# Weight products over 640 tokens: two runs of 320 columns, or a run of 512 and a run of 128

## The chip, the cores and the metric

The kernel runs on one core of one Trainium2 chip. The metric is the device time of one execution in microseconds. Before the change it is 3470.63 us (median of two runs, 3469.88 and 3471.38).

## What is computed

One streaming step of a trunk of two layers over 640 tokens: 512 prompt tokens and 8 running streams of 16. Each layer is a half-weighted SwiGLU feed-forward, a mixer (gated linear attention in the first layer, gated DeltaNet in the second) and a second feed-forward, each followed by a layer norm. Cut to what matters:

```python
def swiglu_ffn(x, w_gu, w_d):
    gate, up = jnp.split(x @ w_gu, 2, axis=-1)
    return (jax.nn.silu(gate) * up) @ w_d

for i in range(DEPTH):
    x = layer_norm(ALPHA * x + 0.5 * swiglu_ffn(x, ffn1_w_gu[i], ffn1_w_d[i]), ...)
    y, s = gla_mixer(x, ...) if i % 2 == 0 else gdn_mixer(x, ...)   # x @ w_in, a chunked recurrence, o @ w_o
    x = layer_norm(ALPHA * x + y, ...)
    x = layer_norm(ALPHA * x + 0.5 * swiglu_ffn(x, ffn2_w_gu[i], ffn2_w_d[i]), ...)
```

All data is float32. The model width is 1024, the hidden width of the feed-forward 2816.

## The kernel before

Activations are kept transposed: 128 features on the partitions, 640 tokens along the free axis (`TOK`), eight such tiles for the width of 1024. Every weight matrix is cut into chunks of 128 output features by up to 1024 input features; there are 368 chunks (`N_CHUNKS`), streamed in the order of use through two buffers, even chunks in one and odd ones in the other (`par`).

A float32 product is made of three fp32r products. ACT copies each chunk into fp32r (`wh`, line 228), POOL subtracts to get the rest (`wl`, line 260), and the activations are split into `xh` and `xl`, or `hh` and `hl` for hidden values, in the same way. SP issues the loads of the chunks.

TensorE takes a chunk as eight (or seven) tiles of 128 input features. For each of them it runs hi x hi, hi x lo and lo x hi over the 640 tokens and accumulates in PSUM, in `gem`, whose shape [128, 2, 2, 512] gives each parity two banks. A matmul can write one bank, so the 640 tokens take two matmuls with the same weights; `HALF` is 320, and each of them writes the first 320 columns of a bank. `pe_tile` (line 210) does this in the feed-forward stages and the output projections. `pe_tile_parts` (line 508) does it for the first pair of chunks of each stage and for the input projections of the mixers, where a few tiles at a time are put between the f32 matmuls of the recurrences, which write `msc`. That order is written out by hand as `parts(a, b)`.

While TensorE fills one parity, the other is read: by ACT (`Silu`, line 306, and copies in the mixers, lines 719, 750, 753, 1256 to 1258, 1313) and DVE (line 327 for gate times up, line 355 for the sum into the residual). They read it as two stretches of 320 through `slot(par)`, and `halves` gives the SBUF side the same shape. Then TensorE may write this parity again (`evacuated`). In the DeltaNet mixer `conv_in` copies a tile into a buffer with room for the convolution's history, in three copies: 320 and 192 columns of the prompt, and the 128 of the streams.

A layer norm (`pe_ln`, `act_ln`, `dve_ln`, `pool_ln`) stands between the stages. The first products of the next stage wait for its tiles of `xh` and `xl` one by one.

Of the kernel before, what the change touches and what calls it, by code (L numbers as in the profile page):

```python
# [31 lines left out]
TOK = SEQ + STREAMS * SLEN  # L32
TT = TOK // P
HALF = TOK // 2
PT = SEQ // P
DEPTH = 2
D_FF = 2816
# [59 lines left out]
def build(nc, wstream, x_in, consts, ln_cols, w_a1, w_a2, b_a, norm_cols, w_ab, a_dt, conv_w, hist_in,  # L97
          gla_s, gdn_s, y_out, gla_p_out, gdn_p_out, hist_out, gla_s_out, gdn_s_out):
    with ExitStack() as ctx:
# [19 lines left out]
        newh = sb("newh", [P, GDN_KH, 4 * (STREAMS + 1) * HIST])  # L119
        work = sb("work", [P, 16384])  # L120
        gem = ctx.enter_context(nc.psum_tensor("gem", [P, 2, 2, 512], F32))
        msc = ctx.enter_context(nc.psum_tensor("msc", [P, 4, 512], F32))

        def view(at, *shape):
# [74 lines left out]
        def pe_tile(pe, T, par, kts, rh, rl, before=None):  # L199

            if not (isinstance(T, int) and T < 2):
                pe.wait_ge(evacuated[par].sem, evacuated[par].at(half(T) - 1))
            pe.wait_ge(lo_ready.sem, lo_ready.at(T))
            for k in range(kts):
                if before:
                    before(k)
                w_hi, w_lo = wh[:, par, k * P:(k + 1) * P], wl[:, par, k * P:(k + 1) * P]
                for n, (w, r) in enumerate(((w_hi, rh), (w_hi, rl), (w_lo, rh))):
                    for s in range(2):
                        mm = pe.matmul(gem[:, par, s, 0:HALF], w, r[:, k, s * HALF:(s + 1) * HALF],  # L210
                                       start=(k == 0 and n == 0), stop=(k == kts - 1 and n == 2))
            mm.then_inc(tile_done.sem, tile_done.by)

        def slot(par):
            return gem[:, par, :, 0:HALF]

        def halves(ap):
            return ap.rearrange("p (s n) -> p s n", s=2)
# [79 lines left out]
        def act_ffn(act, occ):  # L298
            for g, n, f0, b_up, b_down in ffn_parts(occ):
                def up(i):  # L300
                    T = tile(b_up, 2, i, 0)
                    act.wait_ge(tile_done.sem, tile_done.at(T))
                    act_split(act, T, 0)
                    if not (isinstance(T, int) and T < 2):
                        act.wait_ge(evacuated[1].sem, evacuated[1].at(half(T) - 1))
                    act.activation(halves(gate), slot(0), ACT.Silu).then_inc(evacuated[0].sem, evacuated[0].by)
                    act_split(act, tile(b_up, 2, i, 1), 1)
                loop(act, n, up, peel_first=(occ == 0 and g == 0))
                last = g == len(GROUPS) - 1

                def down(i):
                    for par in range(2):
                        T = tile(b_down, 2, i, par)
                        act_split(act, T, par)
                        if last:
                            act_square(act, ("ffn", occ), T, par, i)
                loop(act, KT // 2, down, peel_first=last, peel_last=(b_down + KT == N_CHUNKS))

        def dve_ffn(dve, occ):
            for g, n, f0, b_up, b_down in ffn_parts(occ):  # L320
                def up(i):
                    T = tile(b_up, 2, i, 1)
                    dve.wait_ge(evacuated[0].sem, evacuated[0].at(half(T)))
                    dve.wait_ge(tile_done.sem, tile_done.at(T))
                    if not (isinstance(i, int) and f0 + i < 1):
                        dve.wait_ge(hid_lo.sem, hid_lo.at(f0 + i - 1))
                    dve.tensor_tensor(halves(hid), halves(gate), slot(1), ALU.mult)\  # L327
                       .then_inc(evacuated[1].sem, 1)
                    dve.wait_ge(evacuated[1].sem, evacuated[1].at(half(T)))
                    dve.tensor_copy(hh[:, i, :], hid).then_inc(hid_hi.sem, 1)  # L330
                    dve.wait_ge(hid_hi.sem, hid_hi.at(f0 + i))
                    dve.tensor_tensor(hl[:, i, :], hid, hh[:, i, :].bitcast(F32), ALU.subtract)\  # L332
                       .then_inc(hid_lo.sem, 1)
                loop(dve, n, up, peel_first=(occ == 0 and g == 0))
                dve_down(dve, ("ffn", occ), b_down, 2.0 * ALPHA if g == 0 else 1.0,
                         stats=g == len(GROUPS) - 1)
# [12 lines left out]
        def dve_down(dve, ph, b_down, scale, stats):  # L349
            def body(i):  # L350
                for par in range(2):
                    T = tile(b_down, 2, i, par)
                    xt = x[:, i * 2 + par, :]
                    dve.wait_ge(tile_done.sem, tile_done.at(T))
                    dve.scalar_tensor_tensor(out=halves(xt), in0=halves(xt), scalar=scale, in1=slot(par),  # L355
                                             op0=ALU.mult, op1=ALU.add).then_inc(evacuated[par].sem, 1)
                    if not stats:
                        continue
                    k = i * 2 + (KT * LN_OF[ph] + par)
                    dve.wait_ge(evacuated[par].sem, evacuated[par].at(half(T)))  # L360
                    if isinstance(i, int) and i * 2 + par == 0:
                        dve.tensor_copy(zsum, xt).then_inc(sum_ready.sem, sum_ready.by)
                        dve.wait_ge(sq_ready.sem, sq_ready.at(k))
                        dve.tensor_copy(zsqs, zsq).then_inc(sum_ready.sem, sum_ready.by)
                    else:
                        dve.wait_ge(sum_ready.sem, sum_ready.at(k - 1, 1))
                        dve.tensor_tensor(zsum, zsum, xt, ALU.add).then_inc(sum_ready.sem, sum_ready.by)
                        dve.wait_ge(sq_ready.sem, sq_ready.at(k))
                        dve.tensor_tensor(zsqs, zsqs, zsq, ALU.add).then_inc(sum_ready.sem, sum_ready.by)
            loop(dve, KT // 2, body, peel_first=stats)  # L370
# [125 lines left out]
        def pe_tile_parts(pe, T, par, parts, need=None):  # L496

            if parts[0] == 0:
                if not (isinstance(T, int) and T < 2):
                    pe.wait_ge(evacuated[par].sem, evacuated[par].at(half(T) - 1))  # L500
                pe.wait_ge(lo_ready.sem, lo_ready.at(T))
            for k in parts:
                w_hi, w_lo = wh[:, par, col(k)], wl[:, par, col(k)]
                for n, (w, r) in enumerate(((w_hi, xh), (w_lo, xh), (w_hi, xl))):
                    if need and n != 1:
                        need(k, n // 2)
                    for s in range(2):
                        mm = pe.matmul(gem[:, par, s, 0:HALF], w, r[:, k, s * HALF:(s + 1) * HALF],  # L508
                                       start=(k == 0 and n == 0), stop=(k == KT - 1 and n == 2))
            if parts[-1] == KT - 1:  # L510
                mm.then_inc(tile_done.sem, tile_done.by)
# [202 lines left out]
        def act_gla(act, occ):  # L714
            b = base["gla", 0]

            def copy_in(T, par, j):
                act.wait_ge(tile_done.sem, tile_done.at(T))
                act.copy(halves(a_in[j]), slot(par)).then_inc(evacuated[par].sem, evacuated[par].by)
                act_split(act, T, par)  # L720
            copy_in(b, 0, 0)
            act.wait_ge(gla["rank_mm"].sem, gla["rank_mm"].at(0))
# [16 lines left out]
            def body(i, last=False):  # L739
                h = i  # L740

                def tile_out(n):
# [4 lines left out]
                    T = gla_tile(i, j)  # L747
                    act.wait_ge(tile_done.sem, tile_done.at(T))
                    if j >= 4:
                        act.activation(halves(a_z[j - 4]), slot(par), ACT.Silu).then_inc(evacuated[par].sem, evacuated[par].by)  # L750
                    else:

                        act.copy(halves(a_in[j]), slot(par)).then_inc(evacuated[par].sem, evacuated[par].by)
                    act_split(act, T, par)
                act.dma_start(a_sin.rearrange("p s d n -> p s (d n)"), gla_s[h]).then_inc(a_sld.sem, a_sld.by)
                act.wait_ge(gla["v_mm"].sem, gla["v_mm"].at(h, 0))
# [491 lines left out]
        def act_gdn(act, occ):  # L1248
            b = base["gdn", 0]

            def conv_in(T, par, tilenum, first):

                act.wait_ge(tile_done.sem, tile_done.at(T))
                if not first:
                    act.wait_ge(conv_done.sem, conv_done.at(tilenum - 1))
                act.copy(d_xp[:, HIST:HIST + HALF], gem[:, par, 0, 0:HALF])
                act.copy(d_xp[:, HIST + HALF:XS0], gem[:, par, 1, 0:SEQ - HALF])
                act.copy(d_xp[:, XS0:XPW].rearrange("p (s n) -> p s n", s=STREAMS)[:, :, HIST:],
                                gem[:, par, 1, SEQ - HALF:HALF].rearrange("p (s n) -> p s n", s=STREAMS))\
                   .then_inc(evacuated[par].sem, evacuated[par].by)  # L1260
                act_split(act, T, par)

# [32 lines left out]
            def body(hf, i, last=False):  # L1295
# [8 lines left out]
                def tile_out(j):  # L1304
# [5 lines left out]
                        return  # L1310
                    act.wait_ge(tile_done.sem, tile_done.at(T))
                    act.wait_ge(gdn["att"].sem, gdn["att"].at(s, 1))
                    act.activation(halves(d_z[j - 4]), slot(j % 2), ACT.Silu).then_inc(evacuated[j % 2].sem, evacuated[j % 2].by)
                    act_split(act, T, j % 2)
                for j in range(2):
                    act.wait_ge(gdn["qk_mm"].sem, gdn["qk_mm"].at(s, j))
# [531 lines left out]
```

## Time and profile before

| | |
|---|---|
| median of two runs | 3470.63 us |
| span of the profiled execution | 3467.9 us |
| mean granted TensorE clock | 0.966 |
| TensorE matmuls | 22,028, busy 3303.3 us |
| TensorE weight loads | 22,028, busy 3169.6 us |
| VectorE (DVE) busy | 1445.2 us |
| ScalarE (ACT) busy | 1041.7 us |
| GpSimd (POOL) busy | 1010.5 us |
| moved by DMA | 228.15 MB |

A matmul's record spans more than its turn on the array, since matmuls are pipelined: its start against the next start tells the pace, its duration does not. The same holds for weight loads. The granted clock of 1.00 is 2.4 GHz and 0.50 is 1.2 GHz; a mean between them is a stretch with both.

### The profile page before, as it was taken

To read this page: it belongs to the slowest core of one execution; us is meant where nothing else is said; L and a number is where in the kernel's file an instruction comes from. 1 tells how busy PE (TensorE), PEld (TensorE's weight loads), DVE (VectorE), ACT (ScalarE), POOL (GpSimd) and SP (SyncE) were. 2 spreads that over 40 slices of the span, in tenths; PEclk is the share of its full clock that TensorE was granted. 3 is DMA by queue.
4 is the path that set the end of the run, shared out by engine and by line. 5 is a ranking of instruction groups with operands and counts; after the bars stand their busy time and mean duration, and the time that the engine had idled before them with its cause. 6 is when DMAs were issued, how large, how long until landed. Compare 5 with 4: busy or idle time off the path is not lost.

```text
span 3467.9 us, 56147 instructions
## 1 busy us (share of the span) xinstructions
PE 3303.3 (95%) x22028; PEld 3169.6 (91%) x22028; DVE 1445.2 (42%) x1873; ACT 1041.7 (30%) x1766; POOL 1010.5 (29%) x412
## 2 busy tenths in 40 slices
PE   8999999998899999999998999999999979899997
PEld 8999987877899999999998889889988979899997
DVE  3221361344521225322236566665466656422225
ACT  2111134232431112421113443343343333421112
POOL 3333341121433334433334110112211102433332
PEclk9999998999999999999998899999999989999998
DMA  3222211121122222122221110112111102122222
GB/s 129 73 75 82 73 61 55 62 79 65 55 79 73 79 78 79 55 76 76 79 74 60 31 57 30 56 44 68 46 54 55 37 26 75 55 73 78 79 73 78
DMA packets 61018, 228.15 MB, mean 66 GB/s; under 512 B 7169, under 2 KB 9089, under 8 KB 57618
## 3 DMA queue, kind: packets, MB, share of 16 engines
q1 hardware_dynamic: 55762, 200.40, 18.5%
q10 hardware_dynamic: 5184, 26.74, 2.0%
q8 instruction: 51, 0.84, 0.1%
q14 instruction: 21, 0.17, 0.0%
HBM read 209.89 MB, written 17.22 MB: 65 GB/s over the span
## 4 chain that ended last, share of the span: by engine, by line
PE 87%; DVE 6%; issue 4%; ACT 2%; POOL 1%; DVEq 0%; ACTq 0%; POOLq 0%
PE gem L210 57%; PE gem L508 12%; PE msc L1134 3%; PE msc L1111 3%; PE msc L1126 1%; PE msc L493 1%; POOL xl L458 1%; PE msc L1171 1%; PE msc L400 1%; PE msc L652 1%; PE msc L1184 1%; PE msc L660 1%; PE msc L1192 1%; PE msc L1082 1%; PE msc L671 1%
## 5 line engine op out<-in xcount | busy, mean ns | idle before, releaser
L260 POOL TENSOR_TENSOR wl<-raw,wh 128x1024 fp32r<-128x1024 f32 x368 | 947.4, 2575 | 2359.1 <-ACT wh L228 2358.9
L228 ACT CAST wh<-raw 128x1024 fp32r<-128x1024 f32 x368 | 386.7, 1051 | 1424.1 <-PE gem L210 1402.6
L210 PE MATMUL gem<-xh,wh 128*128 128x320 f32 x2688 | 612.8, 309 | 4.6 <-POOL wl L260 4.6
L210 PE MATMUL gem<-xl,wh 128*128 128x320 f32 x2688 | 612.6, 309 | 0.0
L210 PE MATMUL gem<-xh,wl 128*128 128x320 f32 x2688 | 612.3, 309 | 0.0
L210 PEld LDWEIGHTS gem<-xh,wh 128*128 128x128 f32 x2688 | 449.2, 188 | 5.7 <-POOL wl L260 5.7
L210 PEld LDWEIGHTS gem<-xh,wl 128*128 128x128 f32 x2688 | 449.5, 188 | 0.0
L210 PEld LDWEIGHTS gem<-xl,wh 128*128 128x128 f32 x2688 | 449.3, 188 | 0.0
L327 DVE TENSOR_TENSOR work<-work,gem 128x640 f32<-128x640 f32 x88 | 72.3, 821 | 879.4 <-PE gem L210 843.2
L210 PE MATMUL gem<-hh,wh 128*128 128x320 f32 x1792 | 409.1, 309 | 1.8 <-DVE hl L896 1.8
L210 PE MATMUL gem<-hh,wl 128*128 128x320 f32 x1792 | 408.4, 309 | 0.0
L210 PE MATMUL gem<-hl,wh 128*128 128x320 f32 x1792 | 408.3, 309 | 0.0
L508 PE MATMUL gem<-xh,wh 128*128 128x320 f32 x1280 | 335.3, 345 | 21.7 <-ACT xh L411 10.1
L508 PE MATMUL gem<-xl,wh 128*128 128x320 f32 x1280 | 304.9, 321 | 7.2 <-POOL xl L458 7.1
L508 PE MATMUL gem<-xh,wl 128*128 128x320 f32 x1280 | 305.0, 321 | 0.0
L210 PEld LDWEIGHTS gem<-hh,wh 128*128 128x128 f32 x1792 | 299.8, 188 | 2.4 <-DVE hl L896 2.4
L210 PEld LDWEIGHTS gem<-hl,wh 128*128 128x128 f32 x1792 | 299.8, 188 | 0.0
L210 PEld LDWEIGHTS gem<-hh,wl 128*128 128x128 f32 x1792 | 299.5, 188 | 0.0
L355 DVE SCALAR_TENSOR_TENSOR x<-x,gem 128x640 f32 (+1 forms) x120 | 98.6, 822 | 480.0 <-PE gem L210 480.0
L508 PEld LDWEIGHTS gem<-xh,wh 128*128 128x128 f32 x1280 | 220.9, 201 | 46.4 <-issue 34.7
L332 DVE TENSOR_TENSOR hl<-work,hh 128x640 f32 (+1 forms) x88 | 242.7, 2758 | 10.7
L508 PEld LDWEIGHTS gem<-xl,wh 128*128 128x128 f32 x1280 | 226.1, 199 | 9.2 <-POOL xl L458 9.2
(242 smaller groups left out, 3535.0 us busy)
## 6 DMA issues: line engine op xcount, KB each, us to landing
raw<-wstream SPq DMA_DIRECT2D x368, 512.0 KB, 3.5
work<-gdn_s ACTq DMA_DIRECT2D x8, 1024.0 KB, 4.9
gdn_s_out<-work ACTq DMA_DIRECT2D x8, 1024.0 KB, 4.4
work<-gla_s ACTq DMA_DIRECT2D x4, 1024.0 KB, 5.3
gla_s_out<-work ACTq DMA_DIRECT2D x4, 1024.0 KB, 3.9
x<-x_in SPq DMA_DIRECT2D x2, 1280.0 KB, 8.3
y_out<-x SPq DMA_DIRECT2D x8, 320.0 KB, 2.2
gdn_p_out<-work ACTq DMA_DIRECT2D x8, 128.0 KB, 4.5
```

The source lines that it names most:

```text
L210: mm = pe.matmul(gem[:, par, s, 0:HALF], w, r[:, k, s * HALF:(s + 1) * HALF], start=(k == 0 and n == 0), stop=(k == kts - 1 and n == 2))
L228: act.copy(wh[:, par, :], raw[:, par, :]).then_inc(hi_ready.sem, hi_ready.by)
L260: pool.tensor_tensor(wl[:, par, :], raw[:, par, :], wh[:, par, :].bitcast(F32), ALU.subtract)\
L327: dve.tensor_tensor(halves(hid), halves(gate), slot(1), ALU.mult)\
L332: dve.tensor_tensor(hl[:, i, :], hid, hh[:, i, :].bitcast(F32), ALU.subtract)\
L355: dve.scalar_tensor_tensor(out=halves(xt), in0=halves(xt), scalar=scale, in1=slot(par), op0=ALU.mult, op1=ALU.add).then_inc(evacuated[par] ...
L400: mm = pe.matmul(msc[:, b + s, 0:HALF], ones, flat[:, s * HALF:(s + 1) * HALF], start=True, stop=True)
L458: pool.tensor_tensor(xl[:, k, :], x[:, k, :], xh[:, k, :].bitcast(F32), ALU.subtract)\
L493: mm = pe.transpose(out[:, col(t)], src[:, col(t)], ident)
L508: mm = pe.matmul(gem[:, par, s, 0:HALF], w, r[:, k, s * HALF:(s + 1) * HALF], start=(k == 0 and n == 0), stop=(k == KT - 1 and n == 2))
L1111: mm = pe.matmul(msc[:, bank, col(k)], d_M[:, u, :], d_T[:, u, :], start=True, stop=True)
L1134: mm = pe.matmul(msc[:, bank, col(k)], d_P[:, u, :], d_U[:, u, :], start=True, stop=True)
```

## The change

The 640 columns are cut at 512 in place of 320. `acc` is a flat view of `gem`, in which one parity's two banks are 1024 columns in a row; tokens 0 to 511 fill the first bank, tokens 512 to 639 the first 128 columns of the second. The number of matmuls, their order, weights and sums stay. The readers take one stretch of 640 columns in place of two of 320, and `conv_in` copies the 512 prompt columns at once. The waits are the same.

```diff
+RUNS = ((0, SEQ), (SEQ, TOK))
...
+        acc = gem[:].rearrange("p a s n -> p a (s n)")
...
-                    for s in range(2):
-                        mm = pe.matmul(gem[:, par, s, 0:HALF], w, r[:, k, s * HALF:(s + 1) * HALF],
+                    for lo, hi in RUNS:
+                        mm = pe.matmul(acc[:, par, lo:hi], w, r[:, k, lo:hi],
                                        start=(k == 0 and n == 0), stop=(k == kts - 1 and n == 2))
...
         def slot(par):
-            return gem[:, par, :, 0:HALF]
+            return acc[:, par, 0:TOK]
...
-                    act.activation(halves(gate), slot(0), ACT.Silu).then_inc(evacuated[0].sem, evacuated[0].by)
+                    act.activation(gate, slot(0), ACT.Silu).then_inc(evacuated[0].sem, evacuated[0].by)
...
-                    dve.scalar_tensor_tensor(out=halves(xt), in0=halves(xt), scalar=scale, in1=slot(par),
+                    dve.scalar_tensor_tensor(out=xt, in0=xt, scalar=scale, in1=slot(par),
                                              op0=ALU.mult, op1=ALU.add).then_inc(evacuated[par].sem, 1)
...
-                act.copy(d_xp[:, HIST:HIST + HALF], gem[:, par, 0, 0:HALF])
-                act.copy(d_xp[:, HIST + HALF:XS0], gem[:, par, 1, 0:SEQ - HALF])
+                act.copy(d_xp[:, HIST:XS0], acc[:, par, 0:SEQ])
                 act.copy(d_xp[:, XS0:XPW].rearrange("p (s n) -> p s n", s=STREAMS)[:, :, HIST:],
-                                gem[:, par, 1, SEQ - HALF:HALF].rearrange("p (s n) -> p s n", s=STREAMS))\
+                                acc[:, par, SEQ:TOK].rearrange("p (s n) -> p s n", s=STREAMS))\
                    .then_inc(evacuated[par].sem, evacuated[par].by)
```

The same edit of the loop over runs stands in `pe_tile_parts`, and the other readers of `slot` lose their `halves` in the same way.

## Rows read from the trace of the kernel before

**Rows 1.** The page, busy us (share of the span) and instructions of each engine.

```profile
PE 3303.3 (95%) x22028; PEld 3169.6 (91%) x22028; DVE 1445.2 (42%) x1873; ACT 1041.7 (30%) x1766; POOL 1010.5 (29%) x412
```

**Rows 2.** The page, chain that ended last: shares by engine, then by line.

```profile
PE 87%; DVE 6%; issue 4%; ACT 2%; POOL 1%; DVEq 0%; ACTq 0%; POOLq 0%
PE gem L210 57%; PE gem L508 12%; PE msc L1134 3%; PE msc L1111 3%; PE msc L1126 1%; PE msc L493 1%; POOL xl L458 1%; PE msc L1171 1%; PE msc L400 1%; PE msc L652 1%; PE msc L1184 1%; PE msc L660 1%; PE msc L1192 1%; PE msc L1082 1%; PE msc L671 1%
```

**Rows 3.** Windows, TensorE alone: stretch, us, busy (matmuls), clock, DMA share, GB/s.

```profile
30.00:470.00 440.00, 440.00 (x3002) 1.00 0.25 78
```

**Rows 4.** Windows, the mixers: us; PE, PEld, DVE, ACT, POOL busy (x); clock, DMA, GB/s.

```profile
480.00:800.00 320.00, 301.96 (x1663) 251.58 (x1663) 105.60 (x142) 120.31 (x179) 71.80 (x32) 0.91 0.19 63
1865.00:2400.00 535.00, 498.17 (x3455) 469.01 (x3455) 341.27 (x607) 224.19 (x556) 91.22 (x37) 0.94 0.13 43
2400.00:2900.00 500.00, 464.05 (x3291) 434.85 (x3290) 288.93 (x521) 184.59 (x479) 72.94 (x28) 0.97 0.14 48
```

**Rows 5.** Groups by line: one of each three alike; busy us, mean ns of a record, idle before.

```profile
L210 PE MATMUL gem<-xh,wh 128*128 128x320 f32 x2688 | 612.8, 309 | 4.6 <-POOL wl L260 4.6
L210 PE MATMUL gem<-hh,wh 128*128 128x320 f32 x1792 | 409.1, 309 | 1.8 <-DVE hl L896 1.8
L508 PE MATMUL gem<-xh,wl 128*128 128x320 f32 x1280 | 305.0, 321 | 0.0
```

**Rows 6.** Timeline, a feed-forward stage: start us, us covered, engine, line, count.

```profile
302.00 0.46 PE L210 MATMUL gem<-hh,wl 128*128 128x320 f32 x2
302.15 0.34 PEld L210 LDWEIGHTS gem<-hh,wh 128*128 128x128 f32 x2
302.29 0.31 PE L210 MATMUL gem<-hh,wh 128*128 128x320 f32 x1
```

**Rows 7.** Timeline, line 508 at the start of the first mixer, 1.2 GHz.

```profile
497.67 0.73 PE L508 MATMUL gem<-xh,wh 128*128 128x320 f32 x2
498.21 0.73 PE L508 MATMUL gem<-xh,wl 128*128 128x320 f32 x2
```

**Rows 8.** Timeline: f32 matmuls and loads of the mixers; windows for their clock.

```profile
2044.81 1.45 PE L1216 MATMUL msc<-work 128*128 128x512 f32 x3
...
2025.75 1.39 PE L1171 MATMUL msc<-work 128*128 128x32 f32 x11
...
2025.84 1.20 PEld L1171 LDWEIGHTS msc<-work 128*128 128x128 f32 x10
...
608.00 3.75 PEld L671 LDWEIGHTS msc<-work 128*128 128x128 f32 x17
...
2025.75:2027.10 1.35, 1.35 (x14) 1.00 0.21 85
608.10:611.80 3.70, 3.70 (x19) 0.50 0.00 0
```

**Rows 9.** Timeline: loads of fp32r weights after a short matmul, and after idle time.

```profile
612.05 0.33 PEld L671 LDWEIGHTS msc<-work 128*128 128x128 f32 x1
612.27 0.55 PEld L508 LDWEIGHTS gem<-xh,wh 128*128 128x128 f32 x2
...
28.49 0.30 PEld L210 LDWEIGHTS gem<-xh,wh 128*128 128x128 f32 x2 [0.46 <-POOL wl L260]
```

**Rows 10.** Waits of TensorE: line, releaser, us in total, times, longest us.

```profile
PE msc L493 <- DVE work L1618: 19.5, 6, 3.9
...
PE gem L508 <- ACT xh L411: 10.1, 5, 2.0
...
PE msc L1126 <- DVE work L1563: 9.0, 25, 0.6
```

**Rows 11.** Groups by line, ACT: copies out of PSUM; busy us, mean ns, idle before.

```profile
L1346 ACT COPY work<-msc 128x512 f32<-128x512 f32 x80 | 47.1, 588 | 170.9 <-PE msc L1126 170.9
...
L1256 ACT COPY work<-gem 128x320 f32<-128x320 f32 x32 | 13.5, 423 | 69.0 <-PE gem L508 69.0
...
L1257 ACT COPY work<-gem 128x192 f32<-128x192 f32 x32 | 10.4, 326 | 0.0
...
L753 ACT COPY work<-gem 128x640 f32<-128x640 f32 x12 | 8.3, 692 | 33.7 <-PE gem L508 33.7
...
L757 ACT COPY work<-msc 128x640 f32<-128x640 f32 x4 | 2.8, 693 | 27.8 <-PE msc L493 27.8
```

More of the change, by code:

```diff
@@ L326, in up @@
                         dve.wait_ge(hid_lo.sem, hid_lo.at(f0 + i - 1))
-                    dve.tensor_tensor(halves(hid), halves(gate), slot(1), ALU.mult)\
+                    dve.tensor_tensor(hid, gate, slot(1), ALU.mult)\
                        .then_inc(evacuated[1].sem, 1)
@@ L506, in pe_tile_parts @@
                         need(k, n // 2)
-                    for s in range(2):
-                        mm = pe.matmul(gem[:, par, s, 0:HALF], w, r[:, k, s * HALF:(s + 1) * HALF],
+                    for lo, hi in RUNS:
+                        mm = pe.matmul(acc[:, par, lo:hi], w, r[:, k, lo:hi],
                                        start=(k == 0 and n == 0), stop=(k == KT - 1 and n == 2))
@@ L718, in copy_in @@
                 act.wait_ge(tile_done.sem, tile_done.at(T))
-                act.copy(halves(a_in[j]), slot(par)).then_inc(evacuated[par].sem, evacuated[par].by)
+                act.copy(a_in[j], slot(par)).then_inc(evacuated[par].sem, evacuated[par].by)
                 act_split(act, T, par)
@@ L749, in tile_out @@
                     if j >= 4:
-                        act.activation(halves(a_z[j - 4]), slot(par), ACT.Silu).then_inc(evacuated[par].sem, evacuated[par].by)
+                        act.activation(a_z[j - 4], slot(par), ACT.Silu).then_inc(evacuated[par].sem, evacuated[par].by)
                     else:
-                        act.copy(halves(a_in[j]), slot(par)).then_inc(evacuated[par].sem, evacuated[par].by)
+                        act.copy(a_in[j], slot(par)).then_inc(evacuated[par].sem, evacuated[par].by)
                     act_split(act, T, par)
@@ L1312, in tile_out @@
                     act.wait_ge(gdn["att"].sem, gdn["att"].at(s, 1))
-                    act.activation(halves(d_z[j - 4]), slot(j % 2), ACT.Silu).then_inc(evacuated[j % 2].sem, evacuated[j % 2].by)
+                    act.activation(d_z[j - 4], slot(j % 2), ACT.Silu).then_inc(evacuated[j % 2].sem, evacuated[j % 2].by)
                     act_split(act, T, j % 2)
```

## The prediction

> **What bounds the kernel now.** I read the page first: TensorE is busy for 95% of a span of 3467.9 us, the next engine for 42% [rows 1]. The chain that ended last agrees: 87% of it is TensorE, 57% the products of line 210 and 12% those of line 508 [rows 2]. Those two lines are the weight products that the change rewrites. In a feed-forward stage nothing else is on the path: 440 us hold 3,002 matmuls of line 210 without a gap, at a granted clock of 1.00 (2.4 GHz), 440 / 3002 = 146.6 ns each [rows 3]. In the mixers (line 508 between matmuls on `msc`) TensorE is still busy for 301.96 of 320, 498.17 of 535 and 464.05 of 500 us, at a mean clock of 0.91 to 0.97 [rows 4]. So the price of one run, times the number of runs, is the question.
>
> How many: line 210 has 3 x 2688 + 3 x 1792 = 13,440 runs and line 508 has 3 x 1280 = 3,840, all 320 wide [rows 5]. In pairs (one product over 640 tokens) that is 6,720 and 1,920. Each run has a weight load of its own, though both runs of a pair use the same weights: the loads are as many as the matmuls [rows 1].
>
> **What one run is made of.** The timeline shows the order: matmuls at 302.00 and 302.29 are two apart, a load begins at 302.15, beside the start of a matmul, and the loads follow at the pace of the matmuls [rows 6]. So the weights of run n+1 are loaded while run n streams, and the load doesn't begin earlier than run n does. A run therefore lasts as long as the longer of two things, its own streaming and the load of the next weights. The question is how long a load takes when nothing longer covers it, since 128 columns stream for only 128 / 2.4 = 53 ns.
>
> Streaming first. At the clock of 1.2 GHz the pairs of line 508 start 0.54 us apart (497.67 and 498.21), some 267 ns a run, which is 320 / 1.2: one column a clock, with nothing added [rows 7]. At 2.4 GHz that would be 133.3 ns, and 146.6 is paid: 13.3 ns more. So the 13.3 ns show at 2.4 GHz alone. They could be a fixed price of a run or a slower flow (10% per column); no row here has an fp32r run of another width. The f32 matmuls that take two clocks a column give a lower bound: three of 512 columns end 1.45 us after the first began, (1.45 - 0.59) / 2 = 430 ns, of which half is 215 ns for 512 columns at one clock each, with 2 ns of surplus [rows 8].
>
> The load next. Line 1171's f32 matmuls have 32 columns (27 ns at two clocks each), and yet its ten loads, 0.19 us long each, cover 1.20 us: (1.20 - 0.19) / 9 = 112 ns apart, at clock 1.00. Line 671's have 16 columns, and 17 loads of 0.33 us cover 3.75 us at clock 0.50: (3.75 - 0.33) / 16 = 214 ns [rows 8]. That is the pace of the loads: about 107 ns and some 5 ns more at 2.4 GHz, twice that at 1.2 GHz.
>
> Those loads are f32 ones and ours are fp32r. Two rows tell that ours are as long. Where the first fp32r product comes right behind a matmul of 16 columns at the slow clock, the loads stand at 612.05 (line 671), 612.27 and 612.27 + 0.55 - 0.33 = 612.49 (line 508): 0.22 us apart [rows 9]. After an idle stretch at the full clock, the second fp32r load starts 0.30 - 0.19 = 0.11 us after the first [rows 9]. So the weights of an fp32r run need some 112 ns, which 320 columns cover (146.6) and 128 columns don't (53).
>
> **The change part by part.**
>
> Each pair: two runs of 320 columns, 2 x 146.6 = 293.2 ns, become one of 512 and one of 128. The run of 512 is 213.3 + 13.3 = 226.7 ns if the surplus is fixed, 512 x 146.6 / 320 = 234.6 if it goes with the columns, 215 at least. I take the middle of the first two, 230.6, since no row favours one. The run of 128 is held by the load of the next run's weights: 112 ns, by the row nearest to it (line 1171), or 112 + 13.3 = 125.3 if the surplus comes on top. The pair is 230.6 + 112 = 342.6 ns: **+49.4 ns**. Its bounds are 215 + 112 = 327 (+33.8) and 234.6 + 125.3 = 359.9 (+66.7). At 1.2 GHz the pair goes from 2 x 267 = 534 to 427 + 214 = 641: +107.
>
> The Trainium skill ("TensorE: Matmul & The Clock Gate", section "LDWEIGHTS (loading the stationary operand)") has a load at its columns over 1.2 GHz, 107 ns for 128 whatever the rows are. By that figure alone the pair would be 230.6 + 107 = 338 ns; the row says 112, and the sum goes by the row. The page says it of the wall clock, while here the pace doubled to 214 ns as the granted clock halved.
>
> Line 210: 6,720 pairs x 49.4 ns = +332 us. Everything stays covered there: the splits (ACT 228, POOL 260) and DMAs have more time per chunk than before, and the reads of `gem` by the other parity overlap TensorE as they did.
>
> Line 508: 1,920 x 49.4 = 95 us. Mean clocks of 0.91, 0.94 and 0.97 mean that 18, 12 and 6% of these stages ran at 1.2 GHz [rows 4]; a run there takes about twice as long, so I put 8% of the pairs (154) there, at 107 - 49.4 = 57.6 more: +9. Together 104 us. Part of that falls into time in which TensorE would have waited: in the mixers for DVE and, at each stage's start, for the norm; the larger waits are 19.5, 10.1 and 9.0 us [rows 10]. A wait behind a longer run shrinks only if its cause runs beside that run; I take 25 us off, between 0 and 45. Net +79.
>
> The reads of `gem` in one stretch of 640 in place of two of 320: ACT's copies from `gem` took 692 ns (line 753), those from one stretch of `msc` 693 (line 757) [rows 11]; nothing. In `conv_in` two copies (423 and 326 ns) become one of 512 columns, 588 by line 1346 [rows 11]: 161 ns x 32 = 5 us less for ACT, an engine busy for 30%. It is hidden behind the products of the other parity, and I count nothing.
>
> Sum: 332 + 79 = +411 us on the profiled 3467.9, which is 2.7 below the median of 3470.6: 3467.9 + 411 + 2.7 = **3882 us**.
>
> With the lower bounds: 6,720 x 33.8 = 227, 1,920 x 33.8 + 9 - 45 = 29: 3727. With the upper: 448 + 128 + 9 = 585: 4056.
>
> **The rivals.**
>
> *Not slower: the load hides after all.* If loads of fp32r weights could run further ahead than one matmul, or were short behind short runs, a pair would cost its columns and two surpluses however they are split: 293.2 ns, and the time would stay at 3471 us. For it: the surplus is nil at 1.2 GHz, so something besides columns is in play, and no fp32r run of 128 columns is in the trace. Against it: rows 8 and 9; even f32 loads behind 27 ns of streaming come no closer than 112. It decides where a load takes under 53 + 13 = 66 ns. The Trainium skill ("TensorE: Matmul & The Clock Gate", section "Back-to-back issue gap") gives N / 2.4 + 2.5 ns for an isolated stream of matmuls: 2 x 135.8 = 271.7 for the pair before and 215.8 + 55.8 = 271.7 after, no change; the trace's 146.6 is already above its 135.8. Chance 0.07.
>
> *Faster.* The surplus of 13.3 ns is paid once per load in contention and not by the long run, and the short run hides its load: 215 + 66 = 281 ns, -12 a pair, 8,640 x 12 = 104 us less, 3367. It needs the same short load, against the same rows. Chance 0.02.
>
> *The floor is higher.* If 146.6 ns is itself the pace of an fp32r load with its run, and 320 columns only sit on it, the run of 128 stays at 146.6: 215 + 146.6 = 361.6 (+68.4), 6,720 x 68.4 = 460, 1,920 x 68.4 + 9 - 25 = 115, in all 4046. For it: the surplus. Against it: the first fp32r loads stood 0.11 us apart [rows 9]. Chance 0.07.
>
> *The clock falls.* With streaming broken up by loads, the granted clock of the feed-forward stages could go from 1.00 to 0.50: a pair of 641, 6,720 x 348 = 2.3 ms more. The load-bound stretch of line 1171 kept 1.00 [rows 8]. Chance 0.02.
>
> **How the numbers follow.** The forecast has 0.82, the cases above 0.07, 0.02, 0.07 and 0.02. The forecast's bounds are 3727 and 4056, and the higher floor at 4046 lies within, so 3725 to 4060 holds nearly all of 0.89; what it leaves out is below 2 in 10, and the bounds of the unknown prices make it no narrower. About 2% (69 us) is what a measurement can tell from no change. Faster by more: 0.02. Within 2%: 0.07. Slower: 0.91.
>
> **What would show it.** Right: in 440 us of a feed-forward stage about 440 / 342.6 x 2 = 2,570 matmuls in place of 3,002; starts that alternate, some 112 ns after a run of 128 and 227 to 235 after a run of 512; a clock still at 1.00 there; line 210's share of the chain up. The step from 512 settles whether the surplus is fixed. Wrong: steps of 55 to 67 ns after the short run (the load was hidden), 147 (the floor), a clock of 0.50, or mixers that grow by much less or more than 79 us.

## The result and the profile after

| | before | after |
|---|---|---|
| median of two runs, us | 3470.63 | 3827.36 (3821.92 to 3832.80) |
| ratio to before | | 1.1027, 95% interval 1.1006 to 1.1047 |
| span of the profiled execution, us | 3467.9 | 3831.0 |
| mean granted TensorE clock | 0.966 | 0.969 |

The change costs 357 us. The forecast was 3882 us, between 3725 and 4060.

The page after: busy us, share of the span and instructions of each engine, and the chain that ended last by engine and by line (lines 210 and 508 are 212 and 510 now).

```profile
PE 3693.8 (96%) x22028; PEld 3209.8 (84%) x22028; DVE 1428.0 (37%) x1873; ACT 1041.4 (27%) x1734; POOL 1004.5 (26%) x412
...
PE 92%; DVE 3%; ACT 2%; issue 2%; POOL 1%; ACTq 0%; DVEq 0%; POOLq 0%
PE gem L212 60%; PE gem L510 15%; PE msc L1136 3%; PE msc L1113 3%; PE msc L1128 1%; PE msc L1173 1%; PE msc L495 1%; PE msc L402 1%; PE msc L1218 1%; PE msc L673 1%; PE msc L654 1%; PE msc L1186 0%; PE msc L662 0%; PE msc L1084 0%; POOL xl L460 0%
```

As many matmuls and loads as before [rows 1], and a larger part of a longer span for them [rows 2]. The same stretch of the first feed-forward as in [rows 3], as a window (us; PE, PEld, DVE, ACT, POOL busy; clock; DMA share; GB/s):

```profile
30.00:470.00 440.00, 440.00 (x2590) 387.07 (x2589) 95.28 (x76) 68.88 (x74) 135.97 (x55) 1.00 0.22 67
```

At the same clock 2,590 matmuls fit where 3,002 did. A pair takes 440 / 2590 x 2 = 340 ns in place of 293. The weight loads leave 53 of the 440 us free; before, they were under way in all 440. The timeline shows where the time stands:

```profile
302.03 0.30 PEld L212 LDWEIGHTS gem<-xl,wh 128*128 128x128 f32 x2
302.09 0.50 PE L212 MATMUL gem<-xl,wh 128*128 128x512 f32 x2
302.37 0.30 PEld L212 LDWEIGHTS gem<-xh,wl 128*128 128x128 f32 x2
302.43 0.50 PE L212 MATMUL gem<-xh,wl 128*128 128x512 f32 x2
```

Two readings are possible, and the two kinds of record disagree. By the loads: one begins at 302.03, the next 0.30 - 0.19 = 0.11 us later, the third at 302.37. Steps of 0.11 and 0.23 us: the run of 128 lasts 0.11, the run of 512 lasts 0.23. By the matmuls: the run of 128 starts at 302.37 (the group of two ends at 302.59 and the record of a run of 128 lasts 0.22), and the next run of 512 starts at 302.43, only 0.06 us later. Taken at its word that says the short run costs just its streaming and the wide run 0.28. The forecast had named steps of 55 to 67 ns after the short run as a sign that it was wrong. So the cause was still to be shown.

### The profile page after: what moved, and what is told of

It reads as the page before. It is cut to its first block, busy times and chain, and to the rows that moved or that the text cites. A ratio compares the mean times of both kernels' runs of the same rounds, so it can differ in the third digit from the quotient of the medians.

```text
span 3831.0 us, 56115 instructions
## 1 busy us (share of the span) xinstructions
PE 3693.8 (96%) x22028; PEld 3209.8 (84%) x22028; DVE 1428.0 (37%) x1873; ACT 1041.4 (27%) x1734; POOL 1004.5 (26%) x412
## 4 chain that ended last, share of the span: by engine, by line
PE 92%; DVE 3%; ACT 2%; issue 2%; POOL 1%; ACTq 0%; DVEq 0%; POOLq 0%
PE gem L212 60%; PE gem L510 15%; PE msc L1136 3%; PE msc L1113 3%; PE msc L1128 1%; PE msc L1173 1%; PE msc L495 1%; PE msc L402 1%; PE msc L1218 1%; PE msc L673 1%; PE msc L654 1%; PE msc L1186 0%; PE msc L662 0%; PE msc L1084 0%; POOL xl L460 0%
## 5 line engine op out<-in xcount | busy, mean ns | idle before, releaser
L212 PE MATMUL gem<-xh,wh 128*128 128x512 f32 (+1 forms) x2688 | 675.7, 333 | 2.8 <-POOL wl L262 2.8
L212 PE MATMUL gem<-xl,wh 128*128 128x512 f32 (+1 forms) x2688 | 675.6, 332 | 0.0
L212 PE MATMUL gem<-xh,wl 128*128 128x512 f32 (+1 forms) x2688 | 675.6, 332 | 0.0
L212 PEld LDWEIGHTS gem<-xh,wh 128*128 128x128 f32 x2688 | 402.2, 189 | 58.2 <-POOL wl L262 3.6
L212 PE MATMUL gem<-hh,wh 128*128 128x512 f32 (+1 forms) x1792 | 451.0, 333 | 0.0
L212 PE MATMUL gem<-hl,wh 128*128 128x512 f32 (+1 forms) x1792 | 450.7, 333 | 0.0
L212 PE MATMUL gem<-hh,wl 128*128 128x512 f32 (+1 forms) x1792 | 450.7, 333 | 0.0
L212 PEld LDWEIGHTS gem<-xl,wh 128*128 128x128 f32 x2688 | 402.2, 189 | 54.8
L212 PEld LDWEIGHTS gem<-xh,wl 128*128 128x128 f32 x2688 | 402.2, 189 | 54.8
L510 PE MATMUL gem<-xh,wh 128*128 128x512 f32 (+1 forms) x1280 | 351.6, 357 | 20.5 <-ACT xh L413 10.2
L510 PE MATMUL gem<-xl,wh 128*128 128x512 f32 (+1 forms) x1280 | 337.0, 346 | 7.4 <-POOL xl L460 7.4
L510 PE MATMUL gem<-xh,wl 128*128 128x512 f32 (+1 forms) x1280 | 336.5, 345 | 0.0
L212 PEld LDWEIGHTS gem<-hl,wh 128*128 128x128 f32 x1792 | 268.5, 190 | 36.5
L510 PEld LDWEIGHTS gem<-xh,wh 128*128 128x128 f32 x1280 | 204.5, 200 | 62.4 <-issue 33.7
L510 PEld LDWEIGHTS gem<-xl,wh 128*128 128x128 f32 x1280 | 202.1, 199 | 37.9 <-POOL xl L460 8.7
```

What stands on the lines that cost most here:

```text
L212: mm = pe.matmul(acc[:, par, lo:hi], w, r[:, k, lo:hi], start=(k == 0 and n == 0), stop=(k == kts - 1 and n == 2))
L510: mm = pe.matmul(acc[:, par, lo:hi], w, r[:, k, lo:hi], start=(k == 0 and n == 0), stop=(k == KT - 1 and n == 2))
```

## The experiments

**Theory L** (the forecast's): a run lasts as long as the longer of its own streaming and the load of the next run's weights, 107 to 113 ns at 2.4 GHz. **Theory W**: a wide run streams slowly, a short one costs its streaming alone. The other rivals: the readers' edits and packed banks, the change of bank and width from run to run, loads and runs that add up.

### Only the readers

```diff
-RUNS = ((0, SEQ), (SEQ, TOK))
+RUNS = ((0, 320), (320, TOK))
+OFF = 192      # added to the columns of `acc` in the products and in their readers
...
```

> Two runs of 320 columns as in the kernel before, but laid so that the 640 columns are one stretch across the edge of the two banks, with the readers of the changed kernel (one stretch, conv_in in two copies). Tells the readers' edits from the runs. If the runs alone are the cause: 3471 us, within 10. If the readers or the packed banks cost or give something: a difference of more than 15 us either way.

Measured: 3466.11 us, ratio to before 0.9992 (0.9981 to 1.0002). The readers' edits and the packed layout cost and give nothing that can be told from zero. The 357 us are those of the runs.

### Where the price begins: 384 + 256 and 448 + 192

```diff
-RUNS = ((0, SEQ), (SEQ, TOK))
+RUNS = ((0, 384), (384, TOK))      # in the other kernel 448
+OFF = 128      # in the other kernel 64
...
```

> Runs of 384 and 256, otherwise as the changed kernel. Theory L (a run lasts as long as the longer of its own streaming and the load of the next run's weights, about 107 to 113 ns): 256 columns stream for 107 ns and a surplus, so the load is covered, a pair takes 293 ns as before, 3471 us within 15. Theory W (the start records are taken at their word: a wide run is slow, 280 ns for 512 columns, and a short run takes only its streaming, 60 ns): between 146.6 at 320 and 280 at 512 a run of 384 takes some 191, one of 256 some 117, a pair 308, about 3590 us.

> Runs of 448 and 192. Theory L: 192 columns (80 ns and a surplus) no longer cover the load; 448 columns take 204 to 206 ns, the other run 107 to 113, the pair 312 to 318, that is 19 to 25 ns more than before, and by the changed kernel's 357 us for 46.7 ns a pair some 3615 to 3660 us. Theory W: 235 and 88 ns, a pair of 324, about 3705 us.

Measured: 3465.97 us for 384 + 256 (ratio 0.9988, 0.9979 to 0.9998) and 3622.34 for 448 + 192 (1.0432, 1.0415 to 1.0450). Both are what theory L gave and neither is theory W's (3590 and 3705). Stretches of 300 us of the first feed-forward, TensorE alone, in the kernel with 384 + 256 and then the one with 448 + 192:

```profile
100.00:400.00 300.00, 300.00 (x2048) 1.00 0.24 75
```

```profile
100.00:400.00 300.00, 300.00 (x1917) 1.00 0.23 72
```

300 / 2048 x 2 = 293 ns a pair, as before the change, and 300 / 1917 x 2 = 313. An uneven cut is free as long as the short run still covers a load: 256 columns do (107 ns and a surplus), 192 don't (80 ns and a surplus).

### Half a load behind the short run, half a load behind the long run

```diff
-                        mm = pe.matmul(acc[:, par, lo:hi], w, r[:, k, lo:hi],
+                        m = 64 if lo == 0 and n and not (k == kts - 1 and n == 2) else P
+                        mm = pe.matmul(acc[0:m, par, lo:hi], w[:, 0:m], r[:, k, lo:hi],
```

(In the mirror, `lo == SEQ`; the same in `pe_tile_parts`.)

> The changed kernel, but in the second and third product of each tile (15 of 24 products of a chunk) the run of 512 columns uses 64 of its 128 weight columns, so that the load before it, the one that stands behind the run of 128, is half as long. It leaves out half of the outputs of these products for the 512 prompt tokens. Theory L: the load (about 54 ns) is nearly hidden behind the run of 128, which then takes 58 to 66 ns in place of 108; the pair 290 to 298, 42 to 50 ns less in 5/8 of the pairs: line 210's 6720 x 0.62 x 46 = 192 us and some 40 us in the mixers less, 3585 to 3620 us. Theory W (a wide run streams slowly): no change, 3827 us.

> The mirror of the run with half weights for 512 columns: here the run of 128 columns uses 64 of its weight columns in the same products, so the load behind the run of 512 is half as long. It leaves out half of the outputs of these products for the 128 stream tokens. Theory L: that load was hidden, no change, 3827 us within 15. Theory W: no change either. If loads and runs added up instead of overlapping, both half-weight runs would be faster by the same 200 us.

Measured: 3583.66 us (ratio 1.0335, 1.0312 to 1.0359) where the load behind the short run is halved, and 3842.52 (1.1078, 1.1059 to 1.1096) where the load behind the long run is. The columns that stream are the same in both. The first gives back 244 us of 357, a little more than was expected. The second gives back nothing; it is 15 us slower than the changed kernel, and why, no run shows. On the list only theory L gives this. What counts is the load of the long run's weights, which stands behind the short run. One gap is left, since the edit halves the outputs of the long run together with its load: a long run that is slow because of its outputs would gain by it too. The next kernel closes it. Loads of the kernel that gave the time back, in the timeline:

```profile
302.05 0.25 PEld L213 LDWEIGHTS gem<-hl,wh 128*64 128x64 f32 x2
302.33 0.30 PEld L213 LDWEIGHTS gem<-hh,wl 128*128 128x128 f32 x2
```

The load of 64 columns begins at 302.05 and the next one 0.25 - 0.19 = 0.06 us later, where it was 0.11. So the run of 128 now lasts about its own streaming. At 302.33, with a full load again behind a short run, the step is 0.30 - 0.19 = 0.11.

### The order of the runs

```diff
-                for n, (w, r) in enumerate(((w_hi, rh), (w_hi, rl), (w_lo, rh))):
-                    for lo, hi in RUNS:
+                for lo, hi in RUNS:
+                    for n, (w, r) in enumerate(((w_hi, rh), (w_hi, rl), (w_lo, rh))):
```

> The changed kernel, with line 210 taking the three products of a tile first on the 512 columns and then on the 128, so that a run changes its width and its bank twice a tile and not six times. Theory L: the three loads behind runs of 128 stay as uncovered as they were, 3827 us within 20. If the price lay in the change of bank or of width from run to run, two thirds of line 210's added 314 us would go: about 3620 us.

Measured: 3840.71 us (ratio 1.1075, 1.1056 to 1.1093), 13 us more than the changed kernel, which no run explains. Fewer changes of bank and width bring nothing. Three uncovered loads a tile are left, wherever they stand.

This trace also settles which of the two kinds of record tells the pace, since three runs of 128 follow one another in it:

```profile
302.17 0.22 PE L212 MATMUL gem<-xh,wh 128*128 128x128 f32 x1
302.23 0.28 PE L212 MATMUL gem<-xl,wh 128*128 128x128 f32 x1
302.34 0.27 PE L212 MATMUL gem<-xh,wl 128*128 128x128 f32 x1
```

The second starts 0.06 us after the first, but the third 0.11 after the second, and the run of 512 behind them 0.11 after the third (302.45). So by the matmuls too a short run takes 0.11, and no long run stands between these: that closes the gap left above. Only the first step is short. A record that begins behind a short run is longer by about as much (0.28 and 0.27 in place of 0.22): the wait for the weights lies inside it.

### The price of a run by itself: 256 + 256 + 128, and five runs of 128

```diff
+FINE = ((0, 256), (256, SEQ), (SEQ, TOK))      # in the other kernel five runs of 128
...
+                    ends = (k == 0 and n == 0) or (k == kts - 1 and n == 2)
-                    for lo, hi in RUNS:
+                    for lo, hi in RUNS if ends else FINE:
```

> In 22 of 24 products the 640 columns are runs of 256, 256 and 128. It measures the surplus of a run. Theory L with a surplus that goes with the columns: 2 x 117.5 and 107, a pair 342, as the changed kernel's 340, 3827 to 3850 us. Theory L with a fixed surplus of 13.3 ns a run: 2 x 120 and 113, a pair 353, about 100 us more than the changed kernel, 3920 us. Theory W: 2 x 110 to 117 and 60, a pair 280 to 294, 3400 to 3480 us.

Measured: 3892.07 us (ratio 1.1218, 1.1200 to 1.1237), between the two forecasts of theory L. In the first feed-forward:

```profile
100.00:400.00 300.00, 300.00 (x2513) 1.00 0.19 65
```

With 22 products of three runs and two of two, a product has 2.917 runs, so 300 / 2513 x 2.917 = 348 ns on average and (24 x 348.2 - 2 x 340) / 22 = 349 for three runs. A fixed surplus gave 353, one that goes with the columns 342; neither fits. Pairs can't tell the two apart as long as no load is uncovered, since the columns and the number of runs are the same in them. Single runs can: in the kernel with 384 + 256, over the 300 us shown above, a run of 384 takes 176 ns from start to start and one of 256 takes 117 (means of 1,022 steps, the same by matmuls and by loads). That is 10% on the columns, 16 and 11 ns, as are the 13.3 ns on 320; a fixed 13.3 ns would have given 173 and 120. Where a load is uncovered, the starts of the loads give 205 ns for the run of 448 and 232 for the run of 512, with 108 for the short run each time: 313 and 340 together. 10% would be 235 for 512 columns, so it isn't the same share throughout. What the surplus is, no run shows.

> In 22 of 24 products of a chunk (all but the first and the last, which keep 512 and 128) the 640 columns are five runs of 128. It measures the price of a run of 128 columns by itself. Theory L: every run is held by a load, 107 to 113 ns, a product 535 to 565 ns, in a feed-forward stage about 110 ns a matmul; 5300 to 5600 us in all. Theory W: 60 ns a run, a product about 300 ns, 3500 to 3560 us. If a short run is held only where a wide one follows it, also some 300 ns.

Measured: 8858.47 us, a single run. The forecast of every theory is missed by thousands. Windows of this kernel: most of the first feed-forward, the second, and most of the DeltaNet mixer (us, PE busy, clock, DMA share, GB/s):

```profile
100.00:1600.00 1500.00, 1500.00 (x6908) 1.00 0.06 22
2510.00:4070.00 1560.00, 1560.00 (x7184) 0.50 0.06 22
5883.00:6400.00 517.00, 511.64 (x4330) 1.00 0.11 38
```

Its loads in the last two, in the timeline:

```profile
2999.71 1.19 PEld L214 LDWEIGHTS gem<-hl,wh 128*128 128x128 f32 x5
...
5902.39 0.64 PEld L513 LDWEIGHTS gem<-xh,wh 128*128 128x128 f32 x5
```

In the second feed-forward the clock was granted at 0.50 throughout, though TensorE went from run to run without a gap; in the mixer, where f32 matmuls stand between the runs, it was 1.00. The 1.00 of the first feed-forward is not to be believed: a matmul takes 1500 / 6908 = 217 ns there as in the second, and the first clock on record in this trace is at 1.71 ms. (In the kernels before and after the change the record begins within 18 us.) The runs are load-bound at either clock, as theory L says: (1.19 - 0.33) / 4 = 0.215 us apart at 1.2 GHz and (0.64 - 0.19) / 4 = 0.113 at 2.4 GHz, not 0.06. The price by itself was right; that the clock would stay low was not foreseen for this kernel. Whether it does so in every execution, one run doesn't tell.

### The two places apart

The readers take each tile from where its products put it, with one turn peeled where the layouts meet.

```diff
+TILE_CUT, PART_CUT = 512, 320      # in the other kernel 320, 512
+TILE_OFF, PART_OFF = SEQ - TILE_CUT, SEQ - PART_CUT
...
```

> Only line 210's products (feed-forward and output projections, pe_tile) in runs of 512 and 128; those of pe_tile_parts keep two runs of 320. The loops of the readers are peeled by one turn where the two layouts meet. By the price of 340 ns a pair against 293.3 in a stage where TensorE never waits: 6720 x 46.7 = 314 us more, 3780 to 3790 us.

> Only the products of pe_tile_parts (first pairs and mixers) in runs of 512 and 128; line 210's keep two runs of 320. If the mixers hide much of it, as the stage times of the two traces say (DeltaNet's two stretches 6.4 and 4.5 us longer, the first mixer 29.2): 45 to 60 us more, 3515 to 3530 us. If the forecast's 79 us were right and line 210's part overrated: 3550 us.

Measured: 3778.09 us (ratio 1.0885, 1.0867 to 1.0903) with line 210's products alone, 307 us more than the 3470.80 beside it, and 3510.94 (1.0115, 1.0098 to 1.0132) with the others alone, 40 more. Together 347 of the 357 us. Both came out a few us under what was expected.

## Why the prediction was right, and where its sizes were off

**The mechanism.** The step on which it all rests, that fp32r weights need some 112 ns and 128 columns don't cover them, was read from f32 matmuls and from two places where fp32r loads stood uncovered [rows 8, 9]. It holds: the loads stand 108 ns apart over the short run of the changed kernel and 113 ns apart in runs of 128 alone, both at 2.4 GHz, and the time comes back where that load is halved.

**The pair.** Predicted 342.6 ns, measured 340. By the starts of the loads the run of 512 takes 232 (forecast 230.6) and the short run 108 (forecast 112, from line 1171's f32 loads). That is 6,720 x 2.6 = 17 us too much. That the run of 512 came out so near is partly luck: the forecast took the middle of two readings, 226.7 and 234.6, and neither of them is what was measured.

**Line 210.** Predicted +332, measured +307 alone (314 by the pairs' price). TensorE hardly waits there, 6.4 us in all before [rows 5] and 2.8 after, so next to nothing is hidden.

**Line 508, the term that was mis-sized.** Predicted +79, measured +40. Stretches of the mixers from the first product of line 508 to the last: gated linear attention, DeltaNet's first half, its second half; before, then after (us, PE busy, clock, DMA share, GB/s).

```profile
494.60:799.30 304.70, 292.89 (x1631) 0.92 0.19 64
1880.10:2394.40 514.30, 484.45 (x3395) 0.95 0.13 42
2454.40:2894.30 439.90, 404.99 (x2896) 0.96 0.12 41
```

```profile
567.70:901.60 333.90, 324.80 (x1631) 0.91 0.17 58
2141.40:2662.10 520.70, 502.62 (x3394) 0.97 0.13 41
2729.80:3174.20 444.40, 420.14 (x2897) 0.97 0.12 40
```

The first mixer paid in full: +29.2 us for 576 pairs, 576 x 46.7 = 27. DeltaNet has 672 and 480 pairs, worth 31 and 22 us, and grew by 6.4 and 4.5. The forecast had taken 25 us off for all waits together; DeltaNet alone took 43. About half of that is idle time: in its two stretches TensorE was idle for 64.8 us before and for 42.3 after (the stretch less the busy time). The wait on the DVE line at the head of each turn, 19.5 us [rows 10], is nearly gone:

```profile
PE msc L495 <- DVE work L1619: 0.9, 1, 0.9
```

In the kernel with only these products changed it is 0.9 as well. Most of the other half goes with the clock, which is a little higher in both stretches (0.95 to 0.97 and 0.96 to 0.97): by the clock records of the two traces 89 us of them ran at 1.2 GHz before and 58 after. The f32 loads take 214 ns there in place of 112 [rows 8], so 31 us less of it are worth some 15 us, an estimate. So part of the longer products fell into waiting, and part was won by f32 matmuls at the full clock, while the forecast took the clock as it had been. Its list of larger waits also leaves out two of the norm, 13.2 and 12.0 us; they stayed as they were. That the clock rose because the waits at the head of the turns went is a guess.

**What was counted at nothing.** The readers' edits: 3466.11 us, as counted. `conv_in`'s copy of 512 columns, estimated at 588 ns, took 584 on average (32 copies), in place of 423 + 326.

**The rivals.** The hidden load and the faster case fall with the kernel whose load behind the short run was halved. The higher floor, 146.6 ns for a run of 128, falls with 113. The low clock did not come in the changed kernel's feed-forward (1.00, and a run of 512 columns in 232 ns) but came with runs of 128 alone.

**The sign that misled.** Of the signs named ahead of the result, 2,570 matmuls in 440 us (2,590 came) and the clock were good ones. The step between matmul starts was not: 60 ns after the short run, which the list had under "wrong". The record of a matmul behind a short run begins some 50 ns before its weights are there, and its start doesn't show the wait for the load: that is how the steps of the three short runs in a row read, and the longer records. So what was said of matmul records ahead of the prediction, that start against next start tells the pace, holds only where no run waits for its weights. The starts of the loads alternate by 108 and 232 ns, which adds up to the pair's 340, and a halved load shortens just the step of the short run.

## What to carry to other kernels

Where every matmul brings its own weights, count for each run the longer of its streaming and the load of the next weights, and cut the columns so that the shortest run still covers a load: here 384 + 256 and 320 + 320 cost the same, 448 + 192 costs 4% and 512 + 128 costs 10%. Filling a bank to 512 won nothing here. Read the pace of such a stream from the number of matmuls in a window or from the starts of the loads, and settle a doubt between the two kinds of record by halving the load or by putting short runs in a row.

## What the runs showed of the hardware that was not expected

The granted clock stood at 0.50 through a whole feed-forward stage of runs of 128 columns, with no gap between the instructions (1,560 us, 7,184 matmuls, in a single run), while 512 + 128 kept 1.00. A run of fp32r columns costs some 10% beyond its columns at 2.4 GHz (117 ns for 256, 147 for 320, 176 for 384) and nothing at 1.2 GHz [rows 7]. A matmul can be recorded as started some 50 ns before its weights are loaded. And a granted clock of 1.00 at the start of a trace can mean that no clock is on record there yet, as in the kernel with five runs of 128.
